# HGRN gates, a weight split and squares moved to other rounds of two mixer stages

### Which function is being tuned?

```python
# HGRN2 gates: decay of each state, and the key
logf = jax.nn.log_sigmoid(z) + jnp.log1p(lb * jnp.exp(jnp.minimum(-z, EXP_CLIP)))
k = (1.0 - lb) * jax.nn.sigmoid(-z)
b = jnp.cumsum(lf, axis=2)                   # within a chunk of 64 tokens
# Fox: attention, then a norm of each head
out = lax.map(attend, (jnp.arange(n_blk), q_blocks, f_blocks))
return headwise_rms_norm(out, gain, FOX_DH)  # needs the squares of out
# mLSTM: the queries and keys go through a convolution and silu
qk = jax.nn.silu(causal_depthwise_conv(jnp.concatenate([q, k], axis=-1), conv_w))
```

### What does the change do?

In the Fox stage the HGRN exponential moves from round 7 to 5, the sigmoid from 10 to 6, the second logarithm from 9 to 6, the high split of the last chunk from 14 to 11, its low split from 16 to 12, and the scan (`sums`) from 16 to 14. On GpSimd the root of the S5 mean square moves behind the HGRN gates. In the recurrent stage all sixteen squares stand in iteration 5, ahead of its two decays.

```diff
--- before.py
+++ after.py
@@ -2737,7 +2737,6 @@
             x = g.tensor_scalar(X[:, 2 * f:2 * f + 2, :], X[:, 2 * f:2 * f + 2, :], self.lbt[:, 2, f:f + 1], None, ALU.mult)
         x.then_inc(self.weighed.sem, 1)
         pool.wait_ge(converted.sem, converted.base + 4)
-        root_of_squares(pool)
         link(g.memset(self.rst[:, :, :], 1.0))
         g.memset(self.rst[:, :, 0::64], 0.0)
         pool.wait_ge(self.sigm.sem, self.sigm.base + 1)
@@ -2746,6 +2745,7 @@
         for f in range(2):
             x = g.tensor_scalar(kk[:, f, :], kk[:, f, :], self.lbt[:, 3, f:f + 1], None, ALU.mult)
         x.then_inc(self.ready.sem, 1)
+        root_of_squares(pool)
 
     def logs(self, act):
         a = self.k.nc.scalar
@@ -2919,22 +2919,22 @@
             a.copy(self.gs.hi[:, :, :], self.gT[:, :, :]).then_inc(self.high.sem, 1)
         elif r == 3:
             self.hg.logs(act)
+        elif r == 5:
+            self.hg.exponential(act)
         elif r == 4:
             split_hi(k, act, self.g + 3)
-        elif r == 7:
-            self.hg.exponential(act)
+        elif r == 6:
+            self.hg.sigmoid(act)
+            self.hg.logs2(act)
         elif r == 8:
             act.wait_ge(self.gated.sem, self.gated.base + 1)
             a.activation(self.sq[:, :, :], self.sg[:, :, :], ACT.Square).then_inc(self.squared.sem, 1)
-        elif r == 9:
-            self.hg.logs2(act)
         elif r == 10:
             act.wait_ge(self.gated.sem, self.gated.base + 1)
             for f in range(4):
                 act.wait_ge(self.summed.sem, self.summed.base + f + 1)
                 a.activation(self.cs[:, f, :], k.conv[:, f, :], ACT.Sigmoid).then_inc(self.conv_sigmoid.sem, 1)
-            self.hg.sigmoid(act)
-        elif r == 14:
+        elif r == 11:
             split_hi(k, act, self.g + 4)
         elif r == 15:
 
@@ -2994,9 +2994,10 @@
         if r == 11:
             dve.wait_ge(self.stated.sem, self.stated.base + 1)
             v.tensor_scalar(k.fin[3][:, :, 0], k.pb[7][:, 0:T], 1.0 / 256, EPS, ALU.mult, ALU.add).then_inc(self.mean.sem, 1)
-        elif r == 16:
+        elif r == 12:
+            split_lo(k, dve, self.g + 4)
+        elif r == 14:
             self.hg.sums(dve)
-            split_lo(k, dve, self.g + 4)
 
     def close(self):
         for s in (self.given, self.cubed, self.sigmoid, self.gelu, self.high, self.low, self.gated, self.squared, self.stated,
@@ -3201,11 +3202,12 @@
                 if i == 2:
                     nc.scalar.copy(v1[:, :, :, 0:DH], k.tm[:, 3, :, :].rearrange("p t (h e) -> p t h e", h=4)).then_inc(
                         v1_made.sem, 1)
+                if i == 5:
+                    end.fox_squares(act, 0)
+                    end.fox_squares(act, 1)
                 if i - 1 < steps:
                     decays(2 * i - 2)
                     decays(2 * i - 1)
-                if i in (3, 4):
-                    end.fox_squares(act, i - 3)
             end.gates(act)
 
         @block.tensor
```

### What did one profiled run look like?

One profiled execution on the slowest core, in us unless ns is written; L12 is line 12 of the kernel. 1 busy time (PEld: TensorE's weight loads), 2 busy tenths in 40 slices (PEclk: granted clock), 3 DMA queues, 4 the chain that ended last, 5 costly groups with the idle time before them and its releaser, 6 DMA issues. The chain is left out here.

```text
span 1586.0 us, 18617 instructions
## 1 busy us (share of the span) xinstructions
PE 1505.0 (95%) x7560; PEld 1227.5 (77%) x7560; DVE 817.4 (52%) x1137; ACT 575.5 (36%) x902; POOL 299.1 (19%) x298
## 2 busy tenths in 40 slices
PE   7999999989999999999998899898799999999997
PEld 5887887766788888888886677686678888888885
DVE  4232444478557447343437898577736443333425
ACT  4221544356636313132335322484225232112222
POOL 1000100000024894000003288325112000000000
PEclk9999999999999999999999999998799999999998
DMA  4322211310042223233232212110012233232222
GB/s 180 105 81 85 77 56 47 116 65 1 28 146 81 84 102 106 80 107 106 81 116 80 74 61 80 33 55 27 27 54 80 80 107 106 81 106 98 89 93 80
DMA packets 38859, 129.25 MB, mean 81 GB/s; under 512 B 4677, under 2 KB 23005, under 8 KB 27381
## 3 DMA queue, kind: packets, MB, share of 16 engines
q1 hardware_dynamic: 38484, 127.93, 23.6%
q10 hardware_dynamic: 288, 0.12, 0.0%
HBM read 124.82 MB, written 3.17 MB: 81 GB/s over the span
## 5 line engine op out<-in xcount | busy, mean ns | idle before, releaser
L242 PE MATMUL bank<-xT_hi,ring_hi 128*128 128x512 f32 (+3 forms) x920 | 356.6, 388 | 6.7 <-DVE xT_lo L1643 4.8
L223 DVE TENSOR_TENSOR ring_lo<-ring_raw,ring_hi 128x2048 fp32r<-128x2048 f32 (+2 forms) x113 | 260.6, 2309 | 184.2 <-ACT ring_hi L213 184.1
L242 PE MATMUL bank<-xT_lo,ring_hi 128*128 128x512 f32 (+3 forms) x920 | 352.9, 384 | 0.0
L242 PE MATMUL bank<-xT_hi,ring_lo 128*128 128x512 f32 (+3 forms) x920 | 352.6, 383 | 0.0
L213 ACT CAST ring_hi<-ring_raw 128x2048 fp32r<-128x2048 f32 (+3 forms) x115 | 212.9, 1852 | 244.2 <-DMA ring_raw<-in_w_ff 130.5
L242 PEld LDWEIGHTS bank<-xT_hi,ring_hi 128*128 128x128 f32 (+2 forms) x920 | 174.3, 189 | 49.0 <-issue 8.5
L242 PEld LDWEIGHTS bank<-xT_hi,ring_lo 128*128 128x128 f32 (+2 forms) x920 | 174.1, 189 | 34.2
L242 PEld LDWEIGHTS bank<-xT_lo,ring_hi 128*128 128x128 f32 (+2 forms) x920 | 174.4, 190 | 33.0
L242 PE MATMUL bank<-ring_hi,hid_hi 128*128 128x512 f32 x432 | 169.5, 392 | 3.8 <-DVE ring_lo L223 3.8
L242 PE MATMUL bank<-ring_hi,hid_lo 128*128 128x512 f32 x432 | 169.0, 391 | 0.0
L242 PE MATMUL bank<-ring_lo,hid_hi 128*128 128x512 f32 x432 | 169.0, 391 | 0.0
(11 more groups left out here) (496 smaller groups left out, 2145.7 us busy)
## 6 DMA issues: line engine op xcount, KB each, us to landing
ring_raw<-in_w_ff SPq DMA_DIRECT2D x30, 1024.0 KB, 4.8
ring_raw<-in_w_up SPq DMA_DIRECT2D x22, 1024.0 KB, 4.8
ring_raw<-in_w_proj SPq DMA_DIRECT2D x8, 1024.0 KB, 5.2
ring_raw<-in_w_gates SPq DMA_DIRECT2D x8, 1024.0 KB, 4.8
ring_raw<-in_w_fm SPq DMA_DIRECT2D x12, 512.0 KB, 5.0
ring_raw<-in_w_dn_a SPq DMA_DIRECT2D x6, 1024.0 KB, 4.9
ring_raw<-in_w_proj SPq DMA_DIRECT2D x8, 512.0 KB, 4.3
ring_raw<-in_w_out SPq DMA_DIRECT2D x4, 1024.0 KB, 4.9
```

What stands on the lines that cost most here:

```text
L223: k.nc.vector.tensor_tensor(k.ring.lo[:, g % SLOTS, 0:n], k.raw[:, g % SLOTS, 0:n], plain(k.ring.hi[:, g % SLOTS, 0:n]), ALU.subtract).the ...
L242: mm = k.nc.tensor.matmul(out, x, y, start=first and n == 0, stop=last and n == 3 * len(pairs) - 1)
```

### What were the times without the change?

| | |
|---|---|
| time, median of 3 runs | 1591.85 us (1588.73 to 1591.92) |
| profiled execution: time, span | 1587.83 us, 1586.0 us |
| mean granted TensorE clock | 0.971 |
| TensorE (PE) busy | 1505.0 us, 95% |
| VectorE (DVE) busy | 817.4 us, 52% |
| ScalarE (ACT) busy | 575.5 us, 36% |
| GpSimd (POOL) busy | 299.1 us, 19% |
| 1010 to 1076 us (Fox stage): PE, DVE, ACT busy | 55.31, 51.56, 48.28 us |
| 1076 to 1110 us (recurrent stage, first part): PE, DVE, ACT busy | 29.31, 26.15, 17.56 us |

### What was predicted before the run?

TensorE, nearly back to back in the Fox stage, was taken to bound: moved work counts only where it or the stage's last VectorE work waits. Fox +0.4, recurrent -1.4, sum -1.0 us: 1590.8 us, range 1586.8 to 1593.4.

### Did it help?

Faster: a run takes 0.77% less time than it did.

The changed kernel takes 1577.37 us (median of 4 runs, 1575.86 to 1579.11) beside 1590.29 us for the kernel before: a ratio of 0.9923, 95% interval 0.9899 to 0.9946. It is about 12 us faster; the forecast was 1590.8 us.

A forecast was written before the change was run, and what follows sets the result against it.

The forecast's parts named there:

- earlier splits and scan: End of the Fox stage: scan (2.28 us) and low split (2.27 us) leave the tail, worth about 2.5 us.
- moved squares: Recurrent stage: sixteen squares (6.1 us) move to where ScalarE idled 5.12 us for TensorE; about 1.4 us stays gained.
- gathered HGRN gates: Fox round 6: about 2.1 us more ScalarE work before the copy of `tm`, so about 2 us new TensorE stall.
- missing table load: Fox stage, ScalarE: the change drops one table load of 1.28 us; it counts only where TensorE or last VectorE work waits.
- less 1 us given back: Fox stage: the moved scan and low split stand before probability copies that TensorE awaits, giving back about 1 us.
- collision of the moved split with GpSimd: Fox stage: the moved split collides with GpSimd, one part of the slower case of about 1595.5 us; slower had chance 0.11.
- the forecast's way to slower: New stall lowers TensorE's clock for part of the attention, and moved split collides with GpSimd: about 1595.5 us; slower 0.11.
- the Fox stage as a whole: Fox stage, all its gains and losses together: about 0.4 us longer.
- the sum: Fox stage and recurrent stage together: +0.4 - 1.4 = -1.0 us, no measurable change.
- the new stall: Fox stage: TensorE's HGRN gate product waits about 2 us for the bank freed by the copy of `tm`.

### Why was the prediction wrong?

It forecast 1590.8 us, no measurable change; the kernel took 1577.37 us beside 1590.29.

**Main cause.** In the kernel before, TensorE stood for 3.09 us at the end of the Fox stage, while VectorE finished the scan and the weight split, and the first products behind that pause ran at the 1.2 GHz level (32 matmuls in 3.52 us in place of 2.06). The earlier splits and scan cut the pause to 0.72 us, and TensorE kept 2.4 GHz: the granted clock from 1076 to 1110 us rose from 0.85 to 1.00 in the profiles. With these moves alone the kernel took 1579.53 us beside 1591.12, most of the gain.

Two interventions show that the pause costs time by itself, beyond its length. Filling it in the kernel before with eleven matmuls that nobody reads, with no work moved, took 5 us off (1586.12 beside 1591.12 us, ratio 0.9968). Reopening it in the changed kernel with one needless 2.28 us scan gave the whole gain back by medians (1589.03 us beside 1587.81 for the kernel before in the same series, ratio 0.9995), though the Fox stage got only 2.1 us longer by it (64.02 to 66.15); ten matmuls in the reopened pause took 5.8 us of that off again (1583.22 us). The cost is one of likelihood: with the pause reopened, three of twelve runs were as quick as the filled kernel, and nine were not.

So 5 to 6 us are shown to be the pause. The earlier end of the Fox stage is 1.9 us in the profiles. About 4 of the 10.7 to 11.6 us that the splits and the scan gave alone are covered by neither and stay open.

**The parts.** Alone on the kernel before, the earlier splits and scan gave a ratio of 0.9933, the moved squares 0.9962, the moved gates 1.0032. That is -0.67 - 0.38 + 0.32 = -0.73%, beside -0.77% for all together: the parts add up within their intervals.

**Point by point.**

- The forecast had the gathered HGRN gates stall TensorE by about 2 us. Right: 1.69 us. But the stage also lost a stretch at the lower clock behind the stall (0.79 from 1050 to 1058 us, where it was 1.00). The gates moved alone cost 4.6 us, and the missing table load gained nothing that shows.
- It had the earlier splits and scan worth about 2.5 us, less 1 us given back. In work moved that is about right: alone they shorten the Fox stage by 1.9 us. In time of the kernel they gave 10.7 to 11.6 us. The collision of the moved split with GpSimd, part of the forecast's way to slower, did not come: the split took 2.29 us beside 2.27.
- It had the Fox stage as a whole 0.4 us longer: 1.16 us in the profiles (62.86 to 64.02).
- It had the moved squares give 1.4 us. Alone they gave 6 to 7 us. At an equal clock the fifth HGRN level starts 18.82 us behind the first with the squares moved and 20.87 without (two profiles of each), so the waits themselves are worth about 2 us. The rest fits the same mechanism: TensorE's wait of 1.93 us ahead of that level fell to 0.66, and its 32 matmuls from 3.79 to 2.31 us. No run filled this wait, so for the squares this is read from traces and not shown by intervention.

**The step that failed** is the sizing of the two gains in the sum: 2.5 us less 1 for the end of the Fox stage, which measured 10.7 to 11.6, and 1.4 us for the squares, which measured 6 to 7. The sum priced each pause of TensorE at its own length, and the clock was named only as a way to become slower, behind the new stall. The clock did fall there as feared. But where the change shortened two other pauses, it also took away the lower clock behind them; for the first this is shown by filling the pause, for the second it is read from traces. Both pauses stood in TensorE's timeline of the kernel before, with 32 matmuls that took 3.52 and 3.79 us behind them, where such a group took 2.06 to 2.31 us in levels at the full clock. The work moved comes to about -2 us (-1.9 for the earlier end, +1.7 for the stall, -2 for the waits behind the squares), near the forecast of -1; the other 10 us or so are the clock and the parts that stay open.

The Trainium skill tells of the like on the page "TensorE: Matmul & The Clock Gate", section "HAM oscillation — how this bites in real kernels": in a kernel that waits for DMA between its bursts of matmuls, the wait lets the clock fall, and the next burst starts at the lower rate. The traces agree in kind: 3.79 us for the first level behind 2.90 us of standing still, 2.06 us behind 0.52 us. Here the lower level came behind 1.93 us too (32 matmuls in 3.22 to 3.79 us), a shorter wait than those of that example.

**Still open.** In the two profiles 2.15 us of the 11.5 lie ahead of the Fox stage and 5.8 us behind the recurrent stage, in code that is the same. Behind, part of it is a low clock that reaches out of the recurrent stage (0.93 against 1.00 from 1150 to 1180 us). Ahead, the split follows the gates, though nothing of theirs runs there: with the gates moved, all four profiles have a clock of 0.83 from 860 to 870 and from 880 to 890 us and take 1010.7 to 1011.4 us to the Fox stage; without, all four have 0.66 and take 1012.5 to 1013.6 us. Why that is so, and why the low clock lasts a few us in one execution and 30 or more in another behind like pauses, was not settled.

### What carries over to other kernels?

Where TensorE bounds, price a short pause twice: by its length, and by the matmuls behind it at the lower clock. The sign is a group of matmuls that takes 1.6 to 1.8 times as long as its like elsewhere in the traces, right behind an idle time (here 3.52 us beside 2.06, and 3.79 beside 2.31). A stage boundary where all engines meet is a good place to look first: take VectorE's last work off it, and test by filling the pause with matmuls that nobody reads before moving anything. Compare many runs, since such a pause may cost several us in one run and nothing in the next. And when ScalarE work is gathered to save a table load, look at which PSUM bank's copy lands behind it: here the bank's next product waited 1.69 us for it.

### What did the runs show of the hardware?

Pauses of TensorE of only 1.7 to 3.1 us were followed by a fall of the granted clock, at once or some us later: behind 1.69 us in the Fox stage (0.79 from 1050 to 1058 us; 1.00 in the four profiled kernels without this stall), behind 1.92 to 1.93 us ahead of the fifth HGRN level (32 matmuls in 3.22 to 3.79 us), behind 2.90 to 3.09 us at the end of the Fox stage (3.52 to 3.79 us). Pauses of 0.49 to 0.72 us at the same place had no such fall in the first level (2.06 us in all four kernels that had them), and neither had a pause of 1.58 us ahead of the first transposes of the Fox output in the changed kernel (8 of them in 1.06 us, clock 1.00 from 1150 to 1180 us).

The share of low clock after like pauses varied much: 0.85 from 1076 to 1110 us in the kernel before, 0.56 with the squares alone moved. Executions of the unchanged kernel lay 9 us apart (1583.8 to 1593.2 us): those above 1590 us had a mean granted clock of 0.965 to 0.970, the others 0.971 to 0.976.
